# A hybrid attention and mixture-of-experts layer: TensorE's register loads moved behind the transpose of the hidden rows

## The chip, the cores and the metric

One core of one Trainium2 chip runs the whole kernel as one program. The metric is the device time of one execution in microseconds (us); lower is better. Each kernel is run several times, and the median stands for it.

## The reference, cut to what matters

The layer has two halves. The first (adaLN, differential attention over 512 latent and 256 context rows, a pooling branch, an output projection) is done before the part that is changed begins. The second is a mixture of experts over 512 tokens of 1024 values: 64 experts, 8 for each token, and one shared expert. All numbers are float32.

```python
def swiglu(t, wg, wu, wd):
    return (jax.nn.silu(t @ wg) * (t @ wu)) @ wd

def moe_ffn(h, w_router, router_bias, w_e_gate, w_e_up, w_e_down, ...):
    ...
    def expert_block(args):
        tok, wb, e = args
        xb = t_pad[tok]
        yb = swiglu(xb, w_e_gate[e], w_e_up[e], w_e_down[e])
        return yb * wb[:, None]
    ...
```

w_e_gate and w_e_up are 64 x 1024 x 256, w_e_down is 64 x 256 x 1024: 3 MB for each expert.

## The kernel before

Five engines run instruction streams of their own and meet in semaphores, all written by hand. The streams are those of TensorE (`pe`), VectorE (`dve`), ScalarE (`act`), GpSimd (`pool`) and SyncE (`sp`), which starts the large transfers.

The tokens of each expert are packed into blocks of 64 rows, and a block belongs to one expert. The number of blocks is known only when the routing is done, so the block loop is a hardware loop (`Fori(0, nb, 2)`) on each engine, with two blocks, q = 0 and q = 1, in its body. What block b's expert is stands in a small table in SBUF, `tab`. An engine that needs the number reads it into a register (`value_load`) and works out where in the ring of weights that expert lies (`snap(((e + 1) % NB) * EW)`): the ring `wring` has NB = 5 slots of one expert each. On TensorE a helper, `weights_of(b)` at line 1103, does both, for block b; the profile shows its instructions under line 1104.

Block b passes through these steps:

- GpSimd gathers its token rows by indirect DMA (line 504), VectorE turns them (line 1518, semaphore `s_xte`).
- TensorE multiplies them with gate and up, `gate_up` (line 1111): 8 steps in k, for the two halves of the expert's columns side by side on the left and right 64 columns of the array, 16 `matmul` calls that appear as 32 matmul records. One half of the weights is read from the ring, the other from `cur_g`, a copy that VectorE makes (line 1514, `s_cgu`); for the down weights the copy is `cur_d`, by ScalarE (line 741, `s_cdn`).
- ScalarE applies Silu (line 810), VectorE multiplies by up and by the token's weight into `hmid` (line 1532, `s_hm`).
- TensorE transposes `hmid`, `turn_hidden` (line 1127, one matmul record), and VectorE copies the result to SBUF (line 1536, `s_hte`).
- TensorE multiplies with down, `down` (line 1120, 8 matmul records, `s_dn`), ScalarE copies the result (line 805, `s_yev`), GpSimd adds it to the token sums by indirect DMA (line 511).

TensorE works on two blocks at a time: in its step for block b it transposes block b - 1's `hmid`, then does block b's gate/up and then block b - 1's down, whose slot in the ring is `before`. Between these stand waits, most with a value computed from the loop's register.

SyncE loads the experts in order. Expert n goes into the slot of expert n - 5, and its load (line 423) is started when expert n - 2 has arrived (line 427, which also counts up `s_w`) and when the last down of expert n - 5 is done. So at most two loads are under way. TensorE, VectorE and ScalarE wait for `s_w` before they use an expert's weights.

Of the kernel before, what the change touches and what calls it, by code (L numbers as in the profile page):

```python
# [105 lines left out]
def build(nc, a, hbuf, sums, out):  # L106
    with ExitStack() as ctx:
# [717 lines left out]
        def _(pe):  # L825
# [37 lines left out]
            for n in range(22):  # L863
# [5 lines left out]
                for k in range(KD):  # L869
# [10 lines left out]
                    else:  # L880
                        i = n - 16
# [221 lines left out]
            def weights_of(b):  # L1103
                e = pe.value_load(tab[0:1, bass.ds(b + 1, 1)], min_val=0, max_val=E - 1)
                return e, pe.snap(((e + 1) % NB) * EW)

            def gate_up(q, w0):
                w = wring[:, bass.ds(w0, 2 * CW)].rearrange("p (u k f) -> p u k f", u=2, k=KD)
                for k in range(KD):
                    for g in range(2):  # L1110
                        last = pe.matmul(pp[2][SUB * g:SUB * g + SUB, 512 * q:512 * q + 2 * P]  # L1111
                                         .rearrange("p (u f) -> p u f", u=2),
                                         xT[:, q, k, :], cur_g[:, q, :, k, :] if g else w[:, :, k, 0:P],
                                         start=(k == 0), stop=(k == KD - 1))
                last.then_inc(s_gu, 1)

            def down(q, w0):
                for j in range(FJ):
                    for g in range(2):
                        last = pe.matmul(pp[0][SUB * g:SUB * g + SUB, 512 * q:512 * q + 512],  # L1120
                                         hTb[:, q, SUB * j:SUB * j + SUB],
                                         cur_d[:, q, j, :] if g else wring[:, bass.ds(w0 + (2 * CW + j * D), 512)],
                                         start=(j == 0), stop=(j == FJ - 1))
                last.then_inc(s_dn, 1)

            def turn_hidden(q):
                pe.transpose(pp[3][:, 512 * q:512 * q + P], hmid, ident).then_inc(s_ht, 1)  # L1127
# [30 lines left out]
            pe.wait_ge(s_yev, NT - 1)  # L1158
            with pe.Fori(0, nb, 2) as i:
                for q in range(2):  # L1160
                    before = w0 if q else weights_of(i - 1)[1]
                    e, w0 = weights_of(i + q)
                    pe.wait_ge(s_hm, i + (q + NT))
                    turn_hidden(1 - q)
                    pe.wait_ge(s_xte, i + (q + 1))
                    pe.wait_ge(s_w, e + 2)
                    pe.wait_ge(s_cgu, i + (q + 1))
                    gate_up(q, w0)
                    pe.wait_ge(s_hte, i + (q + NT))
                    pe.wait_ge(s_yev, i + (q + NT))  # L1170
                    pe.wait_ge(s_cdn, i + (q + 1))
                    down(1 - q, before)
# [407 lines left out]
```

## Time and profile before

| | |
|---|---|
| time, median of 3 runs | 1087.92 us (1086.34 to 1088.8) |
| the profiled execution's own time | 1087.92 us |
| its span, first to last instruction | 1085.8 us |
| mean granted TensorE clock | 0.966 |
| TensorE matmul busy | 971.3 us (89%) |
| TensorE weight loads busy | 513.5 us (47%) |
| VectorE busy | 546.6 us (50%) |
| GpSimd busy | 500.0 us (46%) |
| ScalarE busy | 380.2 us (35%) |
| read from HBM | 280.83 MB |

Busy time counts matmuls, weight loads, vector and scalar operations. Register, branch and semaphore instructions are not counted as busy on any engine; the view of a source line shows them apart, and those of TensorE's stream have the name PEldq there. PE is TensorE's matmul side, PEld its weight loads, DVE is VectorE, ACT is ScalarE, POOL is GpSimd, SPq is SyncE's stream, which starts transfers. A matmul's end in the profile is modelled, so two that overlap in the array can show more time than they take up together.

### The profile page before, as it was taken

Reading aid. Unit: us, or ns where it says so; the run is one execution under the profiler, and the core shown is the slowest. Engines: PE = TensorE matmul, PEld = TensorE weight load, DVE = VectorE, ACT = ScalarE, POOL = GpSimd, SP = SyncE. Lnnn points to the kernel's source line nnn. Section 1 sums busy time; section 2 is a strip of 40 time slices with the busy share of each in tenths; the row PEclk is TensorE's granted clock in tenths of the full one; section 3 lists DMA queues with packets and bytes.
Section 4 is the critical chain, followed back from the end, with each engine's and each line's share of the span. In section 5 each row is a group of like instructions: output and inputs, shape, how many; then the busy total and the mean of one; then the engine's idle time right before and its main releaser. Section 6 shows DMA issues by size and latency. Waiting matters only on the chain.

```text
span 1085.8 us, 19400 instructions
## 1 busy us (share of the span) xinstructions
PE 971.3 (89%) x5631; PEld 513.5 (47%) x5632; DVE 546.6 (50%) x835; ACT 380.2 (35%) x824; POOL 500.0 (46%) x349
## 2 busy tenths in 40 slices
PE   0899999899999998889999788899899999998970
PEld 0554444466546554444555344445455555554430
DVE  0545676777167833434554343545455545544435
ACT  3311222377246422323333233233333333333332
POOL 1021333000000035657777456676677777775660
PEclk9999999899999998989999999899999999999995
DMA  9944254900002749999996999999999998999915
GB/s 308 397 157 155 78 193 139 394 2 1 1 39 108 319 153 368 369 397 373 361 314 205 404 385 366 377 329 375 375 369 316 365 386 236 379 382 372 361 36 232
DMA packets 77881, 295.13 MB, mean 272 GB/s; under 512 B 18309, under 2 KB 18897, under 8 KB 58145
## 3 DMA queue, kind: packets, MB, share of 16 engines
q1 hardware_dynamic: 50386, 258.01, 60.6%
q0 software_dynamic: 26048, 34.32, 14.0%
q10 hardware_dynamic: 1424, 2.52, 0.6%
q8 instruction: 11, 0.18, 0.1%
q14 instruction: 12, 0.10, 0.0%
HBM read 280.83 MB, written 36.44 MB: 292 GB/s over the span
## 4 chain that ended last, share of the span: by engine, by line
PE 47%; DMA 31%; issue 9%; DVE 4%; ACT 3%; SPq 3%; POOL 3%; ACTq 0%; DVEq 0%; POOLq 0%
DMA wring<-in_w_e_down 21%; PE psum L1111 15%; PE psum L1120 7%; PE psum L884 6%; DMA heads<-in_w_ada 3%; PE psum L916 3%; PE psum L967 3%; DMA ring<-in_w_ada 3%; PE psum L1077 3%; PE psum L947 3%; PE psum L938 2%; DMA expert_sums<-rows,sidx 2%; POOL ring L493 2%; SPq L423 2%; PE psum L1127 1%
## 5 line engine op out<-in xcount | busy, mean ns | idle before, releaser
L1111 PE MATMUL psum<-wring,rows 128*64 x1664 | 398.1, 394 | 0.9
L1111 PE MATMUL psum<-cur_g,rows 128*64 128x256 f32 x1664 | 398.2, 394 | 0.0
L504 POOL DMA_INDIRECT xg<-h_rows,gidx x214 | 258.9, 1210 | 180.2 <-ACT gidx L745 120.1
L1111 PEld LDWEIGHTS psum<-wring,rows 128*64 128x64 f32 x1664 | 226.7, 141 | 127.5 <-issue 19.7
L1111 PEld LDWEIGHTS psum<-cur_g,rows 128*64 128x64 f32 x1664 | 226.8, 141 | 0.0
L1514 DVE COPY cur_g<-wring 128x2048 f32 x105 | 130.9, 1247 | 170.3 <-issue 85.4
L511 POOL DMA_INDIRECT expert_sums<-rows,sidx x107 | 188.2, 1759 | 38.6 <-issue 36.1
L1120 PE MATMUL psum<-wring,rows 128*64 x420 | 197.9, 593 | 4.1 <-issue 2.7
L1120 PE MATMUL psum<-cur_d,rows 128*64 128x512 f32 x420 | 198.0, 594 | 0.0
L1518 DVE STREAM_TRANSPOSE rows<-xg 128x512 f32<-128x512 f32 x105 | 115.9, 1104 | 29.0 <-DMA xg<-h_rows,gidx 28.2
L741 ACT COPY cur_d<-wring 128x1024 f32 x105 | 109.9, 1046 | 31.1 <-issue 31.1
L805 ACT COPY rows<-psum 128x512 f32<-128x512 f32 x105 | 61.4, 585 | 151.5 <-DMA expert_sums<-rows,sidx 97.9
L884 PE MATMUL psum<-actT,ring 128*128 128x512 f32 (+1 forms) x256 | 98.1, 547 | 1.3 <-DVE actT L1224 1.3
L1120 PEld LDWEIGHTS psum<-wring,rows 128*64 128x64 f32 x420 | 56.4, 137 | 81.7 <-issue 68.8
L810 ACT ACTIVATE rows<-psum 128x128 f32<-128x128 f32 x104 | 28.8, 277 | 181.0 <-PE psum L1111 163.8
L1536 DVE COPY rows<-psum 128x128 f32<-128x128 f32 x104 | 30.3, 292 | 105.6 <-PE psum L1127 84.3
L520 POOL TENSOR_TENSOR heads<-heads,actT 128x512 f32<-128x512 f32 x4 | 5.1, 1271 | 163.3 <-DVE heads L1341 163.3
L493 POOL TENSOR_TENSOR ring<-ring 128x2048 f32<-128x2048 f32 x8 | 36.8, 4598 | 94.2 <-ACT ring L617 94.2
L1127 PEld LDWEIGHTS psum<-cst,rows 128*128 128x128 f32 x105 | 14.6, 139 | 127.3 <-DVE rows L1532 115.2
L884 PEld LDWEIGHTS psum<-actT,ring 128*128 128x128 f32 x256 | 49.7, 195 | 49.0 <-issue 46.8
L1127 PE MATMUL psum<-cst,rows 128*128 128x128 f32 x105 | 34.8, 331 | 40.5 <-DVE rows L1532 39.5
L1532 DVE SCALAR_TENSOR_TENSOR rows<-rows,slot_w,psum 128x128 f32<-128x128 f32 x104 | 34.8, 335 | 48.3 <-ACT rows L810 41.6
(226 smaller groups left out, 959.6 us busy)
## 6 DMA issues: line engine op xcount, KB each, us to landing
wring<-in_w_e_gate SPq DMA_DIRECT2D x64, 1024.0 KB
wring<-in_w_e_up SPq DMA_DIRECT2D x64, 1024.0 KB
wring<-in_w_e_down SPq DMA_DIRECT2D x64, 1024.0 KB
ring<-in_w_ada SPq DMA_DIRECT2D x16, 1024.0 KB, 4.8
ring<-in_w_in SPq DMA_DIRECT2D x4, 2048.0 KB, 30.1
ring<-in_w_ada SPq DMA_DIRECT2D x2, 2048.0 KB, 24.7
heads<-in_w_ada SPq DMA_DIRECT2D x2, 2048.0 KB, 33.3
ring<-in_w_out SPq DMA_DIRECT2D x1, 4096.0 KB, 16.1
```

The costliest lines, as they stand in the source:

```text
L493: pool.tensor_tensor(part[:, 2048:], part[:, 2048:], wrow[1], ALU.add).then_inc(s_part[1], 1)
L504: pool.indirect_dma_start(xg[:, q, 256 * s:256 * s + 256], None, hrows, bass.IndirectOffsetOnAxis(gidx[:, q, s:s + 1].bitcast(U32), 0), bo ...
L511: pool.indirect_dma_start(srows[q], bass.IndirectOffsetOnAxis(sidx[:, q:q + 1].bitcast(U32), 0), ysb[:, q, :], None, bounds_check=2 * T - ...
L741: act.copy(cur_d[:, q], w[:, :, D // 2:]).then_inc(s_cdn, 1)
L805: act.copy(ysb[:, q, :], pp[0][:, 512 * q:512 * q + 512]).then_inc(s_yev, 1)
L884: last = pe.matmul(o, l, r, start=(k == 0), stop=(k == KD - 1))
L1111: last = pe.matmul(pp[2][SUB * g:SUB * g + SUB, 512 * q:512 * q + 2 * P] .rearrange("p (u f) -> p u f", u=2), xT[:, q, k, :], cur_g[:, q, ...
L1120: last = pe.matmul(pp[0][SUB * g:SUB * g + SUB, 512 * q:512 * q + 512], hTb[:, q, SUB * j:SUB * j + SUB], cur_d[:, q, j, :] if g else wrin ...
L1127: pe.transpose(pp[3][:, 512 * q:512 * q + P], hmid, ident).then_inc(s_ht, 1)
L1514: dve.tensor_copy(cur_g[:, q], w[:, :, :, P:]).then_inc(s_cgu, 1)
L1518: dve.transpose(xT[:, q].rearrange("p k (s r) -> p s k r", s=2), xg[:, q, :].rearrange("p (s r k) -> p s k r", s=2, k=KD)).then_inc(s_xte, 1)
L1532: dve.scalar_tensor_tensor(hmid, sg, slot_w[:, bass.ds(i + q, 1)], pp[2][:, 512 * q + P:512 * q + 2 * P], ALU.mult, ALU.mult)\
```

## The change

In TensorE's block loop the two statements that read the table of blocks stood ahead of the wait for `hmid` and of the transpose. They now stand behind the transpose. The slot of the previous block, `before`, was kept from the first half of the body (`w0`) for the second half and read from the table in the first half only; now it is read from the table in both halves. The other engines' streams are the same.

```diff
             with pe.Fori(0, nb, 2) as i:
                 for q in range(2):
-                    before = w0 if q else weights_of(i - 1)[1]
-                    e, w0 = weights_of(i + q)
                     pe.wait_ge(s_hm, i + (q + NT))
                     turn_hidden(1 - q)
+                    e, w0 = weights_of(i + q)
+                    before = weights_of(i + (q - 1))[1]
                     pe.wait_ge(s_xte, i + (q + 1))
                     pe.wait_ge(s_w, e + 2)
                     pe.wait_ge(s_cgu, i + (q + 1))
```

## Rows read from the trace of the kernel before

**Rows 1.** Windows: length; busy PE, PEld, DVE, ACT, POOL; PEclk; DMA share; GB/s.

```profile
405.20:485.80 80.60, 68.47 (x452) 35.45 (x451) 31.26 (x43) 23.81 (x55) 43.14 (x33) 0.92 0.99 372
485.80:599.80 114.00, 112.60 (x822) 58.50 (x820) 58.70 (x80) 42.58 (x100) 86.26 (x60) 1.00 0.93 316
599.80:690.80 91.00, 74.39 (x493) 38.54 (x493) 34.05 (x48) 25.54 (x61) 48.75 (x37) 0.92 1.02 385
690.80:764.30 73.50, 72.96 (x536) 37.78 (x534) 38.17 (x52) 27.60 (x65) 53.47 (x39) 1.00 1.00 354
764.30:780.60 16.30, 12.92 (x85) 6.65 (x83) 5.63 (x8) 4.21 (x10) 9.06 (x8) 0.90 1.02 394
780.60:972.50 191.90, 190.31 (x1396) 99.28 (x1394) 99.47 (x136) 72.32 (x170) 143.53 (x102) 1.00 0.99 347
972.50:1046.60 74.10, 65.68 (x454) 34.17 (x452) 31.25 (x44) 23.39 (x55) 45.09 (x33) 0.95 0.85 301
...
609.70:612.90 3.20, 3.20 (x18) 1.92 (x16) 0.05 (x1) 1.06 (x2) 2.30 (x3) 0.50 1.02 422
```

**Rows 2.** Chain that ended last, a piece of 485.8 to 599.8: start, us, what.

```profile
526.89 3.60 PE psum L1111 x32
...
530.49 1.72 PE psum L1120 x8
...
532.47 3.60 PE psum L1111 x32
```

**Rows 3.** Timeline, one block: start, us, engine, line, operation, idle before.

```profile
543.56 0.43 PE L1111 MATMUL psum<-wring,rows 128*64 x1
...
545.98 1.12 DVE L1518 STREAM_TRANSPOSE rows<-xg 128x512 f32<-128x512 f32 x1
...
547.28 0.28 ACT L810 ACTIVATE rows<-psum 128x128 f32<-128x128 f32 x1 [1.33 <-PE psum L1111]
...
547.70 0.35 DVE L1532 SCALAR_TENSOR_TENSOR rows<-rows,slot_w,psum 128x128 f32<-128x128 f32 x1 [0.61 <-ACT rows L810]
...
548.88 0.33 PE L1127 MATMUL psum<-cst,rows 128*128 128x128 f32 x1
```

**Rows 4.** Lines 1104 and 1163 on TensorE's stream (PEldq), 541.2 and 546.3 onwards: ns, first and last start.

```profile
L1104 PEldq FUSED_REGOPS  x2: 46/98/151, 541.2 to 541.7; - x2
...
L1163 PEldq ALU_OP  x1: 32/32/32, 542.0 to 542.0; - x1
...
L1104 PEldq TENSOR_LOAD <-lamtab x2: 297/297/297, 546.8 to 547.6; - x2
...
L1163 PEldq ALU_OP  x1: 36/36/36, 548.2 to 548.2; - x1
```

**Rows 5.** Lines 1163 and 1166, and the timeline, of a block with late `hmid`.

```profile
L1163 PEldq ALU_OP  x1: 36/36/36, 604.6 to 604.6; - x1
...
L1166 PEldq ALU_OP  x1: 32/32/32, 609.1 to 609.1; - x1
...
607.72 1.09 DVE L1518 STREAM_TRANSPOSE rows<-xg 128x512 f32<-128x512 f32 x1
...
608.73 0.31 DVE L1532 SCALAR_TENSOR_TENSOR rows<-rows,slot_w,psum 128x128 f32<-128x128 f32 x1
...
609.09 0.33 PE L1127 MATMUL psum<-cst,rows 128*128 128x128 f32 x1 [3.54 <-DVE rows L1532]
...
609.44 0.53 PE L1111 MATMUL psum<-wring,rows 128*64 x1
```

**Rows 6.** Line 1127, the transposes: count, ns, first and last start.

```profile
L1127 PE MATMUL psum<-cst,rows x105: 323/328/476, 405.2 to 1052.1; 128*128 128x128 f32 x105
```

**Rows 7.** Waits of the load queue; chain at 582.9.

```profile
SPq L427 <- DMA wring<-in_w_e_down: 257.3, 35, 9.7
SPq L423 <- PE psum L1120: 77.8, 15, 21.2
...
582.91 0.33 SPq L423
```

## The prediction, made before the change ran

> **What bounds the kernel now.** I read the page first, for the balance of the engines (the table above has it: TensorE far ahead), and where the loop over expert blocks lies, which the change touches. The view by stretch comes second, over the loop's 641 us [rows 1]. Three stretches, 379.4 us together, have TensorE busy 99% of the time at a granted clock of 1.00, that is 2.4 GHz. I call them paced by TensorE. In the stretches between them it is busy for 79 to 89%, at a granted clock of 0.90 to 0.95, with the DMA engines full; these are starved of weights. A block has 32 + 8 + 1 matmul records (gate/up, down, transpose), so the paced stretches, 2754 records, hold 67.2 blocks, 5.65 us each, and the starved ones, 1484 records over 262.0 us, 36.2 blocks of 7.2 us.
>
> Third comes the chain that ended last, inside a paced stretch [rows 2]: gate/up 3.60, down 1.72, and 0.26 for the transpose until the next gate/up; 5.58 us from one to the next. There the matrix array alone sets the pace.
>
> Fourth is one such block on all engines [rows 3], to see how much room the chain beside it has. Gate/up starts at 543.56; the Silu reads its result at 547.28, VectorE multiplies at 547.70 for 0.35, so `hmid` is ready at 548.05: 4.49 us after gate/up's start. The transpose that needs it starts at 548.88 only, since the down matmuls hold the array. So `hmid` has some 0.8 us to spare. The change eats from exactly this.
>
> Fifth, the register work of TensorE's own instruction stream, which counts as busy on no engine [rows 4]. One `weights_of` is an address computed (46 ns), a load from SBUF (297), the slot's offset computed (151) and an assertion, with gaps between. In the odd half of the loop its first instruction is at 541.2 and the next statement (line 1163) at 542.0: 0.75 us from the nearer starts, 0.8 by the rounded ones. In the even half there are two; the first load is at 546.8, line 1163 at 548.2: 1.4 us, with the first one's address already at hand. All of it runs while gate/up and down, issued earlier, still keep the array busy [rows 3]. It costs nothing today, and its cover is this backlog of issued matmuls.
>
> **The change, part by part.** The wait for `hmid` and the transpose now come ahead of the register work, and the work is two `weights_of` in both halves instead of two and one. The arithmetic on the array is unchanged.
>
> 1. *More register work.* 52 more calls of about 0.75 us. If the stream were ahead, as now, they would be covered.
>
> 2. *Its place.* What matters is whether the stream stops at the wait. [Rows 5] has a block whose `hmid` came late: line 1163 executed at 604.6, the following statement behind the transpose (line 1166) at 609.1, together with the transpose at 609.09, and `hmid` was done at 609.04. Its own input, the turned tokens, had been there since 608.81. So for 4.5 us nothing behind the waiting transpose was executed. Once through, gate/up's first weight load followed at 609.44, 0.40 us after `hmid`. In the new order everything between, plus two `weights_of`, stands there. I price these at 1.40 us (the even half's two, where one needs no address) to 1.6 us (twice 0.8) and take 1.45, nearest to the closer reading of both halves [rows 4]. Gate/up then starts 0.40 + 1.45 = 1.85 us after `hmid`.
>
>    The Trainium skill would have it otherwise: "Perfetto Trace Analysis", section "Sequencer Loop", lets an engine instruction be pushed into a queue and wait for its semaphore there, while the sequencer goes on to control instructions. By that rule the register work would still run ahead of `hmid` and the sum would be 0; by the row it is the sum below. The row decides, and the rule is kept as a rival.
>
> 3. *A paced block.* `hmid` is ready 4.49 us after gate/up's start, and the next gate/up starts 1.85 us later: 6.34, say 6.35 us from one to the next. The array needs 5.58, so about 0.77 us per block are added, and the array idles that long between transpose and gate/up. Behind the register work on TensorE's stream are the waits for tokens and weights, gate/up and down; on these wait ScalarE (Silu, the copy of the result), VectorE's product, the scatters, and the queue that loads weights into the slot that a down releases. VectorE's transpose for the next block is done by 547.10, 0.6 us before the product [rows 3], and gets more time, so the 4.49 stand. Paced stretches: 67.2 x 6.35 = 426.7 us against 379.4, **+47**.
>
> 4. *Starved stretches.* When weights are late, a late gate/up is followed by a wait for the next weights anyway: in [rows 5] the transpose stood idle for 3.54 us before `hmid` came. There the extra 1.45 us lies inside the 7.2 us per block. But some blocks in these stretches have the short distance too: of the 104 distances between the 105 transposes [rows 6], 646.9 us together, I count 81 under 6.35 us, with a sum of 456.9, and 67 of them are item 3's. All 81 raised to 6.35 give 514.4 - 456.9 = 57.5, so the other 14 add **+10**.
>
> 5. *What the loads give back.* Where a paced stretch ends in starvation while loads had already been following one another, slower blocks only eat the coming wait. The load queue resumes at 582.9 [rows 7], starvation begins at 599.8 [rows 1]: three blocks, 2.3 us. Towards 764 and 972 there are 8 and 10 such blocks (6.2 and 7.7 us), but the long distances there exceed 6.35 by 3.6 and 3.1 us only (9.03 and 7.24, 8.44 and 7.36, of the same transposes), and more can't be absorbed. Together **-9**. The queue's wait for weights to arrive, 257.3 us, against 77.8 for downs [rows 7] says that loads are mostly in a row and that a delay from downs is seldom passed on, so I add nothing for it; passed on in all 15 waits it would be 15 x 0.77 = 12 us, an end for the range.
>
> 6. *First block.* Its gate/up is 1.45 us later: **+1**. The epilogue of the loop and all behind it only shift.
>
> Sum: 47 + 10 - 9 + 1 = +49 us. The profiled execution took 1087.92 us (span 1085.8 and 2.1 around it), which is also the median, so 1137 us.
>
> **Rivals.**
> *The stream passes the wait.* The transpose waits for `hmid` in a queue of the engine, the stream goes on, and the register work stays covered by the backlog: 1088 us. Against it stand the 4.5 us of [rows 5]. Chance 4%. (This is the rule of the Trainium skill quoted above.)
> *Faster.* In the even half the two `weights_of` and the branch end at 548.2, behind `hmid` at 548.05. In the new order the transpose is issued 0.15 us earlier; if the array waited for that, 52 x 0.15 = 8 us would be gained: 1080. It decides only if the register work is covered (the rival above) and the array is free at that moment, and in [rows 3] it is held until 548.88. Chance 2%.
> *Weights are the bound throughout.* DMA share is 0.85 to 1.02 in all stretches [rows 1]. If slower blocks fell almost wholly into waits for weights, only the floor of the chain would be left: 104 x 6.35 = 660 against the 647 us between the first and the last transpose [rows 6], +13: 1101. Against it: the paced stretches are 99% busy, so there is no wait in them to fall into. Chance 8%.
> *Every block pays the whole 1.45 us*, because late downs delay loads and the starved stretches stretch too: 104 x 1.45 = 151, 1239 us. On the same side is a fall of the clock to 1.2 GHz: after 3.54 us of idle array [rows 5] the granted clock was 0.50 from 609.7 to 612.9 [rows 1]. My idle time per block is 0.8 us, so I expect 1.00 to stay in the paced ones. Chance 6%.
>
> **How the numbers follow.** The forecast has 80%, which with the rivals makes 100. Its own range: 0.1 us on the register work is 8 us (80 blocks), the absorption could be 0 to 20, delayed loads up to +12: 1112 to 1165. This holds about 8 in 10, and I keep it as the range. A measurement of this kernel can tell 0.2% (2 us) from no change: faster 0.02, same 0.04, slower 0.94.
>
> **What would show it.** In the profile after, in paced stretches: gate/up starts 6.3 to 6.4 us apart; TensorE's idle time ahead of gate/up's weight load about 0.8 us per block, put down to "issue"; line 1104's loads (about 208 in the loop instead of 156) executed behind the transpose's issue; `hmid` 4.49 us after gate/up's start as before; fewer and shorter waits for weights. The prediction is wrong if those loads run ahead of `hmid` (then nothing changes), if the distance is 5.6 or over 7 us, or if the granted clock falls in paced stretches.

## The result: 3.7% slower

| | before | after |
|---|---|---|
| time, median of 4 runs | 1087.13 us | 1126.97 us (1126.38 to 1128.4) |
| ratio, 95% interval | | 1.037 (1.0347 to 1.0394) |
| span of the profiled run | 1085.8 us | 1126.6 us |
| first to last transpose of the loop | 646.9 us [rows 6] | 688.2 us |

The change costs 40 us; 49 were forecast, 1137 us, and the range of 1112 to 1165 holds the time. The spans differ by 40.8 us, and the distances between the first and the last transpose by 41.3, so all of it is in the block loop.

The chain that ended last, after the change, in a paced stretch (start, us, what). It answers to [rows 2]:

```profile
700.59 0.65 issue
701.24 3.67 PE psum L1111 x32
704.91 1.72 PE psum L1120 x8
706.63 0.26 PE psum L1127
706.89 0.76 issue
```

Down takes 1.72 us as before, and gate/up 3.67 where it was 3.60. New is a piece "issue" between the transpose and gate/up, 0.65 and 0.76 us: TensorE is ready and waits only for its own instruction stream. The same on both sides of the array, from the timeline of one block, and below it line 1104 and line 1166 of that block, in nanoseconds with first and last start (these answer to [rows 3] and [rows 4]):

```profile
548.57 0.35 DVE L1532 SCALAR_TENSOR_TENSOR rows<-rows,slot_w,psum 128x128 f32<-128x128 f32 x1 [1.62 <-ACT rows L810]
...
549.76 0.33 PE L1127 MATMUL psum<-cst,rows 128*128 128x128 f32 x1
550.73 0.42 PE L1111 MATMUL psum<-wring,rows 128*64 x1 [0.64 <-issue]
...
554.87 0.35 DVE L1532 SCALAR_TENSOR_TENSOR rows<-rows,slot_w,psum 128x128 f32<-128x128 f32 x1 [1.49 <-ACT rows L810]
...
556.05 0.33 PE L1127 MATMUL psum<-cst,rows 128*128 128x128 f32 x1
```

```profile
L1104 PEldq FUSED_REGOPS  x3: 46/151/151, 549.0 to 550.1; - x3
L1104 PEldq TENSOR_LOAD <-lamtab x2: 300/300/300, 549.1 to 549.7; - x2
...
L1166 PEldq ALU_OP  x1: 32/32/32, 550.4 to 550.4; - x1
```

Gate/up starts at 550.73 and `hmid` is ready at 554.87 + 0.35 = 555.22: 4.49 us, as before. The array starts the transpose at 556.05, still held by down. The two table reads start at 549.1 and 549.7 and line 1166 behind them at 550.4, so gate/up could not start before. From one transpose to the next are 6.29 us here.

The same rows show where the stream stops and where it does not. Before this `hmid` was ready, at 548.57 + 0.35 = 548.92, TensorE's stream had executed nothing for 2.2 us. Its first register instruction behind the wait starts at 548.96, which the view rounds to 549.0, and the transpose itself only at 549.76. So the stream stops until `hmid` is there, and then goes on without waiting for the transpose to be carried out. It is so in every block of this trace: in all 104 the next register instruction starts 0.05 us after `hmid`.

The same stretches of blocks as in [rows 1], after (length; busy PE, PEld, DVE, ACT, POOL; PEclk; DMA share; GB/s; each window runs from one transpose to another):

```profile
404.20:485.70 81.50, 65.57 (x452) 34.60 (x450) 31.89 (x44) 23.94 (x55) 43.74 (x33) 0.96 0.98 371
485.70:614.60 128.90, 113.05 (x823) 60.36 (x821) 58.02 (x80) 42.10 (x100) 86.97 (x61) 1.00 0.86 286
614.60:700.30 85.70, 71.42 (x495) 37.90 (x493) 34.24 (x48) 25.43 (x60) 49.32 (x37) 0.96 1.02 383
700.30:783.40 83.10, 73.45 (x536) 39.26 (x534) 37.77 (x52) 27.36 (x65) 56.67 (x40) 1.00 0.99 352
783.40:796.10 12.70, 11.31 (x85) 6.06 (x83) 5.81 (x8) 4.21 (x10) 8.69 (x7) 1.00 1.03 401
796.10:1015.30 219.20, 192.06 (x1396) 102.60 (x1394) 98.60 (x136) 71.55 (x170) 147.35 (x103) 1.00 0.91 315
1015.30:1092.40 77.10, 67.87 (x495) 36.28 (x493) 34.85 (x48) 25.25 (x60) 52.23 (x37) 1.00 0.73 248
```

The three paced stretches have grown by 14.9, 9.6 and 27.3 us, 51.8 together. Two starved ones in the middle have shrunk, 91.0 to 85.7 and 16.3 to 12.7. The last, taken to the last transpose in both, went from 79.6 to 77.1, and the first grew by 0.9. So the starved stretches gave back 10.5 us. That is a gain made out of waiting: 12.7 us for two blocks is 2 x 6.35, which means that no wait for weights is left there. The clock is 1.00 in all paced stretches, and 0.96 to 1.00 in the others, higher than before.

The load queue's own waits, as in [rows 7]:

```profile
SPq L427 <- DMA wring<-in_w_e_down: 256.8, 43, 9.3
SPq L423 <- PE psum L1120: 217.8, 30, 29.9
```

It now waits for downs for 217.8 us, where it was 77.8. The loads are ahead of the blocks more often, so TensorE sets the pace nearly everywhere.

### The profile page after: what moved, and what is told of

Its sections match the earlier page's. It is cut to its first block, busy times and chain, and to the rows that moved or that the text cites. A ratio compares the mean times of both kernels' runs of the same rounds, so it can differ in the third digit from the quotient of the medians.

```text
span 1126.6 us, 19556 instructions
## 1 busy us (share of the span) xinstructions
PE 959.6 (85%) x5631; PEld 516.1 (46%) x5632; DVE 541.8 (48%) x835; ACT 378.8 (34%) x824; POOL 510.8 (45%) x349
## 4 chain that ended last, share of the span: by engine, by line
PE 65%; DMA 16%; issue 8%; DVE 5%; ACT 3%; POOL 2%; SPq 1%; ACTq 0%; POOLq 0%; DVEq 0%
PE psum L1111 30%; PE psum L1120 13%; DMA wring<-in_w_e_down 6%; DMA ring<-in_w_ada 4%; DMA heads<-in_w_ada 3%; PE psum L916 3%; PE psum L967 2%; PE psum L1077 2%; PE psum L884 2%; PE psum L947 2%; PE psum L938 2%; PE psum L1127 2%; POOL ring L493 2%; DVE heads L1247 1%; PE psum L1054 1%
## 5 line engine op out<-in xcount | busy, mean ns | idle before, releaser
L1111 PE MATMUL psum<-wring,rows 128*64 x1664 | 387.6, 387 | 85.0 <-issue 83.7
L1111 PE MATMUL psum<-cur_g,rows 128*64 128x256 f32 x1664 | 388.1, 387 | 0.0
L1111 PEld LDWEIGHTS psum<-wring,rows 128*64 128x64 f32 x1664 | 222.3, 138 | 205.9 <-issue 109.8
L1111 PEld LDWEIGHTS psum<-cur_g,rows 128*64 128x64 f32 x1664 | 222.3, 138 | 0.0
L511 POOL DMA_INDIRECT expert_sums<-rows,sidx x107 | 201.3, 1881 | 34.1 <-issue 32.7
L1120 PE MATMUL psum<-wring,rows 128*64 x420 | 197.4, 592 | 1.4 <-issue 1.4
L1120 PEld LDWEIGHTS psum<-wring,rows 128*64 128x64 f32 x420 | 57.5, 137 | 74.4 <-issue 60.5
L1120 PEld LDWEIGHTS psum<-cur_d,rows 128*64 128x64 f32 x420 | 57.5, 137 | 0.0
```

Of the source, the lines that this page charges most:

```text
L511: pool.indirect_dma_start(srows[q], bass.IndirectOffsetOnAxis(sidx[:, q:q + 1].bitcast(U32), 0), ysb[:, q, :], None, bounds_check=2 * T - ...
```

## The experiments

All times in us; "before" is the kernel before on the same chip, timed in the same rounds. The ratio is the one on record, which differs a little from the quotient of the two medians. The loop is from the first to the last transpose, 104 distances.

| kernel | what stands behind the wait for `hmid` | time | before | ratio (95%) | loop |
|---|---|---|---|---|---|
| order_only | two reads, one read in turn | 1105.17 | 1083.23 | 1.0182 (1.0148 to 1.0216) | 665.7 |
| twice_ahead | none, 209 reads ahead of it | 1084.23 | 1083.23 | 1.0002 (0.9979 to 1.0025) | 643.8 |
| before_slot_late | one read | 1090.74 | 1083.23 | 1.0061 (1.0037 to 1.0085) | 650.3 |
| three_behind | three reads | 1181.55 | 1083.23 | 1.0890 (1.0844 to 1.0935) | 743.6 |
| light_before | none, light loads | 1020.15 | 1083.44 | 0.9418 (0.9381 to 0.9455) | 581.3 |
| light_after | two reads, light loads | 1111.75 | 1083.44 | 1.0263 (1.0222 to 1.0304) | 672.5 |
| turn_inside | none, wait inside gate/up | 1083.11 | 1083.44 | 0.9994 (0.9975 to 1.0012) | 647.0 |
| light_gather_late | two reads, light loads | 1099.49 | 1080.73 | 1.0159 (1.0109 to 1.0210) | 660.4 |
| light_after_again | two reads, light loads | 1112.10 | 1080.73 | 1.0287 (1.0236 to 1.0338) | 672.5 |

A "read" is one `weights_of`: table load, slot computed, assertion.

### Place against number

order_only moves the statements and keeps their number:

```diff
-                    before = w0 if q else weights_of(i - 1)[1]
-                    e, w0 = weights_of(i + q)
                     pe.wait_ge(s_hm, i + (q + NT))
                     turn_hidden(1 - q)
+                    before = w0 if q else weights_of(i - 1)[1]
+                    e, w0 = weights_of(i + q)
```

> Only the place is changed: the kernel before with its own table reads (two in the even half of the loop body, one in the odd half) moved behind the transpose. Chain theory (a block takes the larger of 5.58 us and 4.49 + 0.40 + the register work behind the wait for the hidden rows): 6.30 us after two reads, 5.64 us after one, 5.97 on average, so some +15 to +20 us once waits for weights have taken their part: 1102 to 1107 us. Rival, the number of reads costs and not their place: 1087, as before. Rival, each read behind the wait costs the same without a threshold (3 of the 4 reads of the full change): three quarters of the full change's 40 us, 1117 us.

twice_ahead raises the number and keeps the place:

```diff
-                    before = w0 if q else weights_of(i - 1)[1]
                     e, w0 = weights_of(i + q)
+                    before = weights_of(i + (q - 1))[1]
                     pe.wait_ge(s_hm, i + (q + NT))
                     turn_hidden(1 - q)
```

> Only the number is changed: both halves read the table twice, ahead of the wait for the hidden rows. Chain theory: covered by matmuls already issued, 1087 us, within 2 us of before, and paced blocks stay at 5.58 us. Rival, the number of reads costs: 52 x 0.75 = 39 us more, 1126 us, the whole of the change.

Measured: 52 more reads ahead of the wait change nothing (1.0002, 0.9979 to 1.0025), and the move alone costs 1.8%. So the place is what costs, and the number counts only behind the wait. In order_only the blocks alternate. Weight loads of three successive transposes (timeline, start and us):

```profile
701.00 0.14 PEld L1127 LDWEIGHTS psum<-cst,rows 128*128 128x128 f32 x1 [0.81 <-DVE rows L1532]
...
707.46 0.14 PEld L1127 LDWEIGHTS psum<-cst,rows 128*128 128x128 f32 x1 [0.81 <-DVE rows L1532]
...
713.13 0.14 PEld L1127 LDWEIGHTS psum<-cst,rows 128*128 128x128 f32 x1 [0.81 <-DVE rows L1532]
```

6.46 us after two reads, 5.67 after one; 6.30 and 5.64 were expected. One read behind the wait costs 0.09 us over the 5.58 of [rows 2], a second one some 0.75 more: there is a threshold, as the chain theory has it, and no fixed price of a read.

### How many reads

before_slot_late leaves one read behind the wait and issues gate/up ahead of the other:

```diff
                     pe.wait_ge(s_hm, i + (q + NT))
                     turn_hidden(1 - q)
                     e, w0 = weights_of(i + q)
-                    before = weights_of(i + (q - 1))[1]
...
                     gate_up(q, w0)
+                    before = weights_of(i + (q - 1))[1]
                     pe.wait_ge(s_hte, i + (q + NT))
```

> The changed kernel with its second read (the slot of the block before, needed only for down) moved on, behind the issue of gate/up; one read of 0.75 us stays between the transpose and gate/up. Chain theory: 4.49 + 0.40 + 0.75 = 5.64 us for a block, at most 5.7, so +2 to +8 us against before: 1089 to 1095 us. Rival without a threshold: half of the full change's 40 us, 1107 us. Rival, the number of reads costs: 1127 us.

three_behind adds a read whose result is not used:

```diff
                     turn_hidden(1 - q)
+                    weights_of(i + q)
                     e, w0 = weights_of(i + q)
                     before = weights_of(i + (q - 1))[1]
```

> The changed kernel with a third read of the table (its result unused) behind the transpose. Chain theory: 6.35 + 0.75 = 7.1 us for a block, no waits for weights are left to take a part, so 104 x 7.1 = 738 us for the loop against 688 after the change and 647 before: 1177 to 1187 us. Rival without a threshold: half as much again as the full change, 1147 us.

Measured: with one read 0.6% (some 6.6 us), with three 8.9% (some 96 us). With one read the middle distance is 5.74 us, 0.1 over the 5.64 expected. In three_behind the 105 transposes start from 400.6 to 1144.2: 743.6 us for 104 distances, 7.15 each; 7.1 was expected. By the ratios, one, two and three reads behind the wait cost some 7, 40 and 96 us, so the first costs 7 us, the second 33 and the third 56. The third falls short of 104 x 0.75 = 78 us because it still takes away waits for weights and long reads (below), of which the expectation had said that none were left: the changed kernel's 688.2 us held some 28 us above 104 x 6.35, and three_behind's 743.6 hold 5 above 104 x 7.1.

### Where the other half of the cost went

The chain costs 0.77 us per block, 80 us over 104 blocks, and 41 were measured. The forecast was that waits for weights take the rest. To see it, the loads are made light, so that these waits are gone, in both kernels. An eighth of each expert's columns is loaded from the fifth expert on, and the blocks then multiply with what an older expert left in the slot; the routed sums are therefore others than the reference's.

```diff
                 for s, src in enumerate(srcs):
...
+                    if n >= NB:
+                        dst, src = (dst[:, :, 0:128], src[:, :, 0:128]) if s == 2 else (dst[:, 0:256], src[:, 0:256])
                     sp.dma_start(dst, src).then_inc(s_wl[n % NB], 16)
```

> The kernel before, but every expert from the fifth on loads only an eighth of its columns of gate, up and down (the rest of the slot keeps an older expert's weights, so the routed sums are others). Waits for weights should be gone. Chain theory: all blocks at 5.58 us, 104 x 5.58 = 580 us plus a few us for scatters, against 647 for the loop: 1020 to 1032 us. It is the partner of the next kernel.

> The changed kernel with the same light loads (an eighth of each expert's columns from the fifth on, the rest is an older expert's). Theory that waits for weights took part of the change's cost: the difference to its partner is the full 104 x 0.77 = 80 us, 1100 to 1112 us. Rival, the change costs 0.4 us per block on average and nothing was absorbed: the difference stays at 40 us, 1066 us. If the long table reads (0.4 to 1.0 us, 23 of 209 in the changed kernel) come from the weight traffic, they should be gone here; if they come from the gathers' start on GpSimd, they stay.

The transposes of light_before (in these kernels their line is 1129):

```profile
L1129 PE MATMUL psum<-cst,rows x105: 323/328/329, 402.6 to 983.8; 128*128 128x128 f32 x105
```

That is 581.3 us, 104 x 5.59: every block is paced by the array. light_after takes 672.5, so the pair differs by 91.2 us in the loop where the real kernels differ by 41.3. The absorption theory holds. But 91 is more than 80. The rest is in the table reads, counted here for light_after_again (ns, minimum, median, maximum):

```profile
L1106 PEldq TENSOR_LOAD <-lamtab x209: 295/302/1002, 401.5 to 1076.1; - x105
```

The median is 302 ns, yet 39 of 209 take over 360, up to 1002; what they take over 300 ns adds up to 13 us. In light_before the longest is 342 ns. It isn't the weight traffic, which is at its lightest here. All but one are the first read behind the wait. During one of them, 0.3 us after its start, GpSimd starts a gather. First the read, then the gather:

```profile
L1106 PEldq TENSOR_LOAD <-lamtab x1: 754/754/754, 543.8 to 543.8; - x1
```

```profile
544.09 1.04 POOL L506 DMA_INDIRECT xg<-h_rows,gidx  x1 [1.25 <-ACT gidx L747]
```

The same holds for 98 of the 104 first reads in this trace: a gather starts 0.29 to 0.32 us after the read does. Yet only 38 of the 98 are long, and the other 60 end after their usual 0.30 us or so. So a gather's start at that moment does not by itself make a read long.

### Long reads and the gather

ScalarE writes the indices that start the gather right after the Silu, about when `hmid` is ready. light_gather_late has it do so after the copy of the down result:

```diff
-                    gather_index(i + (q + 3), 1 - q)
                     keep_y(i + (q + NT + 1), 1 - q, i * 8 + 16)
+                    gather_index(i + (q + 3), 1 - q)
```

> The changed kernel with light loads (an eighth of each expert's columns from the fifth on, the rest an older expert's), and in ScalarE's loop the copy of the gather's indices stands behind the copy of the down result, so GpSimd starts the gather about 1 us later and not during TensorE's first table read. If the gather's start is what lengthens that read (39 of 104 first reads over 360 ns in the light changed kernel), those are gone, the block takes 6.35 us on average and the time falls by some 10 us, to 1100. If not, 30 to 50 long reads remain and the time stays at 1110 to 1113.

> The same kernel as light_after, as the partner of the kernel above on the same chip: 1111 us, some 40 long first reads.

The same reads in light_gather_late:

```profile
L1106 PEldq TENSOR_LOAD <-lamtab x209: 296/299/353, 400.1 to 1062.8; - x105
```

No read is longer than 353 ns, and the loop, from 401.5 to 1061.9, takes 660.4 us, 104 x 6.35. That is the mean of two kinds of block, 6.41 us in one half of the loop's body and 6.29 in the other. The time falls by 12.6 us against its partner, about what the long reads had added. So the long reads come with the place of the gather's index copy in ScalarE's stream. Whether the gather's start lengthens them or something that moves with it does, and why 60 of 98 stay short, the runs don't tell.

### A wait taken off the chain

turn_inside starts from the kernel before and puts the wait and the transpose behind the first of gate/up's eight steps:

```diff
-            def gate_up(q, w0):
+            def gate_up(q, w0, inside):
...
                 for k in range(KD):
+                    if k == 1:
+                        inside()
...
                     e, w0 = weights_of(i + q)
-                    pe.wait_ge(s_hm, i + (q + NT))
-                    turn_hidden(1 - q)
...
-                    gate_up(q, w0)
+                    def hidden():
+                        pe.wait_ge(s_hm, i + (q + NT))
+                        turn_hidden(1 - q)
+                    gate_up(q, w0, hidden)
```

> The kernel before with the wait for the hidden rows and the transpose moved into gate/up, behind its first of 8 steps. The wait is then off the chain, since the hidden rows have 5.5 us more to be ready than gate/up's start needs. Chain theory: paced blocks stay at 5.5 to 5.6 us, limited by the array; in starved stretches gate/up follows the turned tokens directly instead of the hidden rows (0.4 to 0.7 us earlier for each of some 20 starved blocks, mostly eaten by the next arrival): 1080 to 1088 us. Rival, VectorE becomes late, since it gets the transposed rows later: over 1095 us.

Measured 0.9994 (0.9975 to 1.0012): no difference. VectorE does not become late, and the few tenths in starved blocks are not seen. No kernel of the study that computes the whole layer beats the one before.

## Why the prediction was right, and which term was off

- *The stream stops at the wait* (item 2): right, but [rows 5] is weaker evidence than item 2 makes of it. The instruction of line 1166 also waits for the turned tokens, which came at 608.81, so only the 0.28 us from there to 609.09 speak for a stop at `hmid`, and not 4.5 us. The rest of the same trace is stronger: in 82 of the 104 blocks of the kernel before that instruction starts 0.05 us after `hmid`, and in 56 of these the turned tokens had been there for over 0.4 us. In the trace after, the register work starts 0.05 us after `hmid` in all 104 blocks, and twice_ahead against order_only shows that its place behind the wait is what costs. The rule of the Trainium skill ("Perfetto Trace Analysis", "Sequencer Loop"), by which the engine's instruction would wait in a queue while the sequencer goes on, would have given 1088 us. The trace after speaks against it for this case, a transpose that waits for a register's value: the stream stood still until `hmid` was ready.
- *The price of two reads, 1.45 us, and the distance of 6.35 us* (items 2 and 3): right. Without long reads and waits for weights the average is 660.4 / 104 = 6.35, and `hmid` keeps its 4.49 us. That it fits to the hundredth is luck: the two halves of the body take 6.41 and 6.29 us, and the price had been chosen from 1.40 to 1.6.
- *Paced stretches, +47*: measured +51.8. The missing 5 us are about what the long reads add, which [rows 4] did not show: in the profile after 23 of 209 take over 360 ns, 21 of them in the paced stretches, and all reads together have some 6 us more above 300 ns than before.
- *Starved stretches, what the loads give back, and first block (items 4 to 6), +10 - 9 + 1 = +2*: measured -10.5. The term that was mis-sized is the -9 of item 5. I had kept the starved blocks' long distances as they were and let only three onsets of starvation absorb anything, 9 us. In fact each slower block, in starved stretches too, let the loads get further ahead, and later starvation never came: the distances over 7 us in the loop fell from 21 to 10, and after 656 us only one is left, of 7.02. In sum the waits for weights fell from about 646.9 - 580.3 = 67 us over the array's floor to 688.2 - 660.4 - 6 = 22 us over the chain's, 45 given back. My forecast implies 31. In the terms of the sum, with items 4 and 6 left at +10 and +1, item 5 should have been some -21 instead of -9.
- *The first block's +1* is inside the first stretch's +0.9 us and can't be told apart.
- *Delays passed on to the loads, 0*: no cost of this kind is seen. The queue waits for downs almost three times as long (217.8 us against 77.8), and the starved stretches still became shorter. A small cost hidden in their -10.5 us is not excluded.
- *The clock*: 1.00 in the paced stretches, as expected; an idle array of 0.65 to 0.76 us per block did not lower it.
- The two errors, +5 and -12.5, make the 8 us between 49 and 41.

## What to carry over

Where an engine's stream stops at a semaphore wait, everything written behind the wait, register work too, is on the chain from that semaphore to the next instruction; ahead of the wait it can run under work already issued. In this kernel that had a threshold: write down the slack (here 5.58 - 4.49 - 0.40 = 0.69 us) and compare it with the register work (0.75 us for one table read, 1.45 for two): one read cost some 7 us in all, two 40. When a second resource already makes the kernel wait, a slower chain pays in part with those waits, so count all of them as cover, and a floor with the waits removed tells how much there is.

## What the runs showed that I had not expected

A register load from SBUF of 0.30 us took up to 1.03 us on TensorE's stream mostly when it was the first behind the wait and a gather was started on GpSimd meanwhile. Most first reads that met a gather in the same way kept their 0.30 us. With the gather's start moved, in the kernels with light loads, the longest of 209 was 353 ns and the time 12.6 us shorter. The cause is open.
